# Order of the two column segments inside a matmul tile of layer 0

## The diff under test

The loop over the column segments moves outside. `gemm` now runs all its input tiles for the 512 columns, then all for the 256. `gemm_k`, `part` and the value tiles, which take one input tile or a few in a step, run the three products of an input tile for the 512 columns, then for the 256. Where there is one segment, nothing changes.

```diff
             def gemm(pi, w, slot, terms):
 
                 n = len(terms)
-                for k, (c, r, m, hi, lo) in enumerate(terms):
-                    for q, (x, y) in enumerate(((W_hi, hi), (W_hi, lo), (W_lo, hi))):
-                        for s0, sn in segs(w):
+                for s0, sn in segs(w):
+                    for k, (c, r, m, hi, lo) in enumerate(terms):
+                        for q, (x, y) in enumerate(((W_hi, hi), (W_hi, lo), (W_lo, hi))):
                             ins = mm(pair(pi)[0:m, s0:s0 + sn], x[0:r, slot, c:c + m], y[0:r, s0:s0 + sn],
                                      k == 0 and q == 0, k == n - 1 and q == 2)
                 return ins
 
             def gemm_k(pi, w, slot, k, n, hi, lo):
 
-                for q, (x, y) in enumerate(((W_hi, hi), (W_hi, lo), (W_lo, hi))):
-                    for s0, sn in segs(w):
+                for s0, sn in segs(w):
+                    for q, (x, y) in enumerate(((W_hi, hi), (W_hi, lo), (W_lo, hi))):
                         ins = mm(pair(pi)[:, s0:s0 + sn], x[:, slot, P * k:P * k + P], y[:, k, s0:s0 + sn],
                                  k == 0 and q == 0, k == n - 1 and q == 2)
                 return ins
...
                     for k in range(k0, k1):
                         c, r, m, hi, lo = terms[k]
-                        for q, (x, y) in enumerate(((W_hi, hi), (W_hi, lo), (W_lo, hi))):
-                            for s0, sn in segs(w):
+                        for s0, sn in segs(w):
+                            for q, (x, y) in enumerate(((W_hi, hi), (W_hi, lo), (W_lo, hi))):
                                 ins = mm(pair(pi)[0:m, s0:s0 + sn], x[0:r, slot, c:c + m], y[0:r, s0:s0 + sn],
                                          k == 0 and q == 0, k == len(terms) - 1 and q == 2)
                     return ins
...
                                 k = 4 * g + kk
-                                for q, (x, y) in enumerate(((W_hi, H_hi), (W_hi, H_lo), (W_lo, H_hi))):
-                                    c = 256 * kk + P * m
-                                    for s0, sn in segs(T):
+                                c = 256 * kk + P * m
+                                for s0, sn in segs(T):
+                                    for q, (x, y) in enumerate(((W_hi, H_hi), (W_hi, H_lo), (W_lo, H_hi))):
                                         ins = mm(pair(NV_TURNS[m] % 3)[:, s0:s0 + sn], x[:, b % 2, c:c + P],
                                                  y[:, k, s0:s0 + sn], k == 0 and q == 0, k == KT - 1 and q == 2)
```

## The program it belongs to

```python
def merge_branches(h, branches, p):
    y = 0
    for i, o in enumerate(branches):
        y = y + jax.nn.sigmoid(h @ p['w_gate'][i] + p['b_gate'][i]) * (o @ p['w_branch'][i])
    return y @ p['w_out']

def conv_ffn(h, p):
    up = dwconv3(h @ p['w_up'], p['conv_w'], p['conv_b'])
    a, g = jnp.split(up, 2, axis=-1)
    return (jax.nn.silu(g) * a) @ p['w_down']

def layer(x, cx, c, c_ctx, p, pos, ctx_out):
    ...
    h = modulate(x, sh1, sc1)
    hc = modulate(cx, csh1, csc1)
    na, mla, sg, gqa = token_mixing_inputs(h, p, pos)
    na_c, mla_c, sg_c, gqa_c = token_mixing_inputs(hc, p, None)
    ...
    x = x + g1[:, None] * merge_branches(h, (o_na, o_mla, o_sg, o_gqa), p)
    x = x + g2[:, None] * conv_ffn(modulate(x, sh2, sc2), p)
    if ctx_out:
        ...
        cx = cx + cg1[:, None] * merge_branches(hc, (oc_na, oc_mla, oc_sg, oc_gqa), p)
        cx = cx + cg2[:, None] * conv_ffn(modulate(cx, csh2, csc2), p)
    return x, cx
```

## Where the time went without the edit

| what | value |
|---|---|
| time, median of 3 runs | 2367.3 us (2363.57 to 2370.78) |
| profiled execution, its own time | 2372.06 us |
| its span | 2370.4 us |
| TensorE matmul busy | 2280.5 us (96%) |
| TensorE weight load busy | 1898.3 us (80%) |
| VectorE busy | 1352.4 us (57%) |
| ScalarE busy | 937.0 us (40%) |
| granted TensorE clock, mean | 0.994 of full speed |

### Profiler output for the unedited kernel

The page is one execution under the profiler, slowest core; times in us unless marked ns, Lnnn a source line. Parts: engine busy times, 40 slices in busy tenths (PEclk is TensorE's granted clock), DMA queues, the critical chain, the costliest instruction groups (busy, mean ns, idle before and its releaser), DMA issues.

```text
span 2370.4 us, 35088 instructions
## 1 busy us (share of the span) xinstructions
PE 2280.5 (96%) x12916; PEld 1898.3 (80%) x12916; DVE 1352.4 (57%) x1954; ACT 937.0 (40%) x1381; POOL 163.6 (7%) x169
## 2 busy tenths in 40 slices
PE   6999988999999999999999999999999998999999
PEld 6788766888888878888888876776688877888887
DVE  6565576466667475425534566556745566645545
ACT  3455566422223243213312345546643334423332
POOL 2113010000000000000000002120100000000000
PEclk9999999999999999999999999999999999999999
DMA  7112110243343311111111131121045552322223
GB/s 284 45 54 72 36 40 19 89 152 134 133 142 124 125 54 62 62 63 62 62 63 62 62 127 54 63 71 52 16 142 176 174 177 77 106 95 92 97 98 115
DMA packets 58624, 221.25 MB, mean 93 GB/s; under 512 B 6720, under 2 KB 6720, under 8 KB 57872
## 3 DMA queue, kind: packets, MB, share of 16 engines
q1 hardware_dynamic: 44496, 160.46, 19.5%
q0 software_dynamic: 14016, 59.26, 7.1%
HBM read 214.45 MB, written 5.24 MB: 93 GB/s over the span
## 4 chain that ended last, share of the span: by engine, by line
PE 85%; DVE 7%; ACT 3%; issue 2%; DMA 2%; PEldq 0%; SPq 0%; DVEq 0%; PEld 0%; ACTq 0%
PE PS L611 83%; PE PS L903 2%; DVE TM L1462 1%; ACT W_hi L1081 1%; ACT XY L1081 1%; DVE H_lo L1462 1%; DVE F_lo L1459 1%; DVE XY L1462 1%; ACT TM L1081 1%; DVE W_lo L1459 1%; DVE SM L1664 1%; DVE ROPE L1515 1%; DMA ROPE<-w_mod 1%; ACT H_hi L1081 0%; DMA XY<-x_in 0%
## 5 line engine op out<-in xcount | busy, mean ns | idle before, releaser
L611 PE MATMUL PS<-H_hi,W_hi 128*128 128x512 f32 (+1 forms) x2256 | 690.2, 359 | 25.1 <-DVE H_lo L1462 9.6
L611 PE MATMUL PS<-H_hi,W_lo 128*128 128x512 f32 (+1 forms) x2256 | 682.7, 356 | 0.0
L611 PE MATMUL PS<-H_lo,W_hi 128*128 128x512 f32 (+1 forms) x2256 | 677.5, 353 | 0.0
L1459 DVE TENSOR_TENSOR W_lo<-W_st,W_hi 128x1024 fp32r<-128x1024 f32 x278 | 344.8, 1241 | 571.7 <-ACT W_hi L1081 570.2
L1081 ACT ACTIVATE W_hi<-W_st 128x1024 fp32r<-128x1024 f32 x278 | 293.8, 1057 | 841.0 <-PE PS L611 830.9
L611 PEld LDWEIGHTS PS<-H_hi,W_hi 128*128 128x128 f32 x2256 | 378.5, 190 | 105.8 <-issue 33.3
L611 PEld LDWEIGHTS PS<-H_lo,W_hi 128*128 128x128 f32 x2256 | 374.0, 189 | 62.4 <-issue 2.7
L611 PEld LDWEIGHTS PS<-H_hi,W_lo 128*128 128x128 f32 x2256 | 375.5, 190 | 59.0
L611 PE MATMUL PS<-F_hi,W_hi 128*128 128x512 f32 (+1 forms) x968 | 295.9, 355 | 13.3 <-DVE XY L1462 5.5
L611 PE MATMUL PS<-F_hi,W_lo 128*128 128x512 f32 (+1 forms) x968 | 293.8, 352 | 0.0
L611 PE MATMUL PS<-F_lo,W_hi 128*128 128x512 f32 (+1 forms) x968 | 292.9, 351 | 0.0
(11 more groups left out here) (129 smaller groups left out, 2061.7 us busy)
## 6 DMA issues: line engine op xcount, KB each, us to landing
W_st<-w_all SPq DMA_DIRECT2D x278, 512.0 KB, 3.5
RA<-w_mod POOLq DMA_DIRECT2D x40, 512.0 KB, 3.7
TM<-w_mod POOLq DMA_DIRECT2D x40, 512.0 KB, 3.7
RA<-w_ada SPq DMA_DIRECT2D x8, 512.0 KB, 8.7
XY<-bias_na POOLq DMA_DIRECT2D x2, 1792.0 KB, 7.3
RA<-w_mod SPq DMA_DIRECT2D x6, 512.0 KB, 8.1
XY<-x_in SPq DMA_DIRECT2D x4, 768.0 KB, 11.5
x_spill<-XY POOLq DMA_DIRECT2D x1, 3072.0 KB, 11.1
```

The costliest lines, as they stand in the source:

```text
L611: return nc.tensor.matmul(o, lhsT, rhs, start=start, stop=stop)
L1459: return nc.vector.tensor_tensor(o, a, b, f)
```

## Measured

The kernel needs nearly the same time, 0.2% less.

The median is 2363.09 us over 14 runs (2358.86 to 2366.82), against 2367.89 us over 14 runs of the kernel before (2361.65 to 2372.43). The ratio is 0.998, interval 0.9972 to 0.9988: faster by 4.8 us, with an interval of 2.8 to 6.6 us (the ratio's interval times 2367.89). The forecast was 2356 us, faster by 11.3 us.

What follows compares the result with a forecast made beforehand. TensorE, busy for 96% of the span, was taken to bound the kernel where the change acts. Gains of 10.4, 0.6 and perhaps 0.5 us gave 2367.3 - 11.5 = about 2356 us, range 2347 to 2368.

Steps and rivals of the forecast that it cites:

- runs of one size do away with a slow rhythm: Merge and up tiles: the 6 to 7 ns a pair they pay over down tiles would go without alternating sizes.
- The new order: Whole tile of 24 pairs: 9 x 231 + 15 x 227 + 24 x 119.3 ns = 8.35 us, against 8.49 us alternating.
- The forecast's way to a slower kernel: Whole-tile 256-column runs at some 131 ns: a pair costs 362 ns, time about 2393 us; chance of slower 0.06.
- the price of the old order: Alternating pairs: 353.6 ns in merge, 353.9 ns in first FFN's up tiles, 347.9 ns in its down tiles.
- the forecast 11.5 us: Whole kernel: 10.4 us from gate and up tiles, 0.6 us from branch products, perhaps 0.5 us from input stage.
- All 42 up tiles: FFN up tiles: 0.14 us gained on each, as on 32 gate tiles, 10.4 us together.
- the two stretches of down tiles, forecast to stay: Down tiles, like out tiles, already run at 347.9 ns a pair, so no gain.
- the 0.5 us put on the input stage: Input stage: a gain of perhaps 0.5 us, on the path.

## Afterwards

### Why the prediction was wrong in size

**The direction was right, and so was the idea that runs of one size do away with a slow rhythm.** Before the change, matmuls of 512 and 256 columns alternated within a tile, and in part of layer 0 such a pair took 353.3 ns where the two sizes in runs of their own take about 348. That rhythm was removed.

**The new order was priced right.** A tile of 24 pairs was forecast at 8.35 us from runs of one size that stood elsewhere in the trace of before; it measures 8.34 us in the timeline and 133.69/16 = 8.36 us over 16 up tiles. The forecast's way to a slower kernel, 256-column runs at 131 ns a matmul, did not happen: they took 119.6 ns. No run shows whole tiles at 131 ns.

**The step that failed is the price of the old order: that merge and up tiles pay the slow rhythm of alternation, and down tiles do not.** It was read from one execution as a property of these stages. It is not one. Seven long stretches of layer 0 (the merge in two pieces, the up tiles of three FFN groups, the down tiles of two) were read in four profiles of the unchanged kernel before. Each stretch shows one of two lengths, in different combinations: the merge at 297.05 us three times and 291.45 us once, group 1's up tiles at 135.91 us once and 133.36 us three times, group 0's down tiles at 66.80 us twice and 68.08 us twice. An alternating stretch therefore runs at 346.7 or at 353.3 ns a pair, and which one differs between executions of the same program. **The main cause of the measured outcome is that the change replaces this draw by one fixed rate of about 348 ns, a little above the fast rhythm and well below the slow one.** The seven stretches took 827.93, 826.03, 822.52 and 824.60 us before, 825.27 us on average, and take 819.86 us after: 5.4 us, where the times show 4.8 us (interval 2.8 to 6.6). How far the forecast was off was in part luck, as it hung on which execution had been profiled: against the third profile the change gains 822.52 - 819.86 = 2.7 us in these stretches, against the first 8.1 us.

**Where the forecast 11.5 us went.** Three parts:
- About 2 us were never there even in the first profile. All 42 up tiles were charged with the slow rhythm, but the 14 of group 0 ran at 116.72/336 = 347.4 ns a pair in it, which the forecast overlooked: 14 x 0.14 us = 2.0 us.
- About 1.3 us: against the first profile, the two stretches of down tiles, forecast to stay, rose by 0.26 us each and group 0's up tiles by 0.29 us, as runs cost more than the fast rhythm, and the 0.5 us put on the input stage did not show (with its tiles and the other tiles that are done in steps changed alone, the ratio was 1.0002, interval 0.9988 to 1.0015). That leaves 8.2 us, against the 8.1 us between the profiles of the two kernels.
- 2.7 us: the first profile of before was a slow draw, 827.93 us against 825.27 us on average. Its own time, 2372.06 us, stood 4.8 us above the median of 2367.3 us on which the forecast was based, but a long time alone does not show a slow draw: the fourth profile took 2372.20 us, and its seven stretches 824.60 us. That leaves the 5.4 us above.

**The gain lies in whole tiles.** With whole tiles alone in runs, the kernel took 0.9986 of before (interval 0.9975 to 0.9998), and its seven stretches 819.85 us, the same as with the full change.

**What fixes the rhythm is settled only in part.** When the first pair of each whole tile alone was turned to 256 columns first, neighbouring tiles ran at 346.7 and 353.3 ns a pair in turn, with no wait between them; the merge took 294.43 us, midway between its two lengths, and the kernel 1.0009 of before (0.9994 to 1.0025). So a turned pair could swap the rhythm, and without one a stretch kept its rhythm to the end. But in the merge's output tiles, with the same pair turned, the rhythm stayed slow from tile to tile, so the order of the pair alone does not fix it. Why one rhythm costs 6.6 ns more a pair, what picks it at the start of a stretch, and when a turned pair swaps it, stays open.

### To carry to other kernels

Before a gain is counted from a rate in one profile, see whether the same kind of work runs at two rates in it, and take the unchanged kernel's profile again: if stretches change sides, the gain is the average over executions, not the difference to the slow one. The profiled execution's own time does not tell which rates it drew: here two executions of 2372 us differed by 3.3 us in the stretches in question. Grouping matmuls of one size gave a steady rate here, but it was worth only its distance to the mean of the old rates, 0.2% of the kernel.

### What the runs showed of the hardware

TensorE ran alternating matmuls of 512 and 256 columns, each with its own weight load, at two steady rates 2% apart, 346.7 and 353.3 ns a pair, at an unchanged granted clock. Busy time by stretch for group 1's up tiles, first in the first profile of before and then after the change (stretch, busy us of TensorE's matmuls, its weight loads, VectorE, ScalarE and GpSimd with their instructions, then granted clock, share of DMA and GB/s):

```profile
...
1045.00:1182.00 137.00, 136.38 (x771) 117.89 (x771) 69.72 (x92) 42.43 (x46) 0.00 (x0) 1.00 0.18 62
...
1040.00:1174.00 134.00, 133.69 (x768) 118.13 (x768) 69.66 (x92) 42.12 (x46) 0.00 (x0) 1.00 0.20 63
...
```

The clock is 1.00 of full speed in both, the 2.4 GHz level, though the stretch of before ran at the slow rhythm. It is 1.00 too in the same stretch of the second profile of before, which ran at the fast one; so the granted clock is not what tells the rhythms apart. Behind a change from 256 to 512 columns, the first nine matmuls took 230 ns each and later ones 226.7 ns, in the up tile after the change. The Trainium skill, "TensorE: Matmul & The Clock Gate", section "Back-to-back issue gap", says that spacing in a stream of weight loads and matmuls is set by both together, which no run here tests by itself, and gives about 131 ns for a sustained matmul of 512 columns; this trace has 226.7 ns, nearer to the same section's figure for an isolated one, about 216 ns, and the measurement decides.
